# Weighted expert outputs: added to the residual rows in DRAM tile by tile, or gathered and combined after the last tile

## The chip, the cores and the metric

One core of a Trainium2 chip runs one program. The metric is the device time of one execution, in microseconds (us). TensorE is called PE here, VectorE DVE, ScalarE ACT, GpSimd POOL and SyncE SP. Each of them works through a queue of instructions in order; semaphores tie the queues together.

## The reference

One encoder layer, in float32, on 768 rows of 1024 columns (512 rows of a prompt and 256 of a sample): `x = x + mixer(rmsnorm(x))`, then `x = x + hier_moe(rmsnorm(x))`, then `y = rmsnorm_final(x)`. The mixer is two attention branches; the change doesn't touch it. The mixture of experts, cut to its core:

```python
gl = t @ w_group; gi = argmax(gl); gw = softmax(gl)[gi]        # one of 4 groups per row
tv, ti = top_k((t @ w_router)[gi], 2)                          # two of its 4 experts
tw = softmax(tv) * gw; eid = gi * 4 + ti
dense_w = sum(one_hot(eid, 16) * tw)
for e in range(16):                                            # 1024 -> 256 -> 1024
    he = silu(t @ w_exp_gate[e]) * (t @ w_exp_up[e])
    out += dense_w[:, e] * (he @ w_exp_down[e])
```

Each row is wanted by two experts, so there are 1536 pairs of a row and an expert, each with a weight.

## The kernel before, in words

Every matrix product is done in three passes: each float32 operand is split into a rounded high part (made by ACT, `..._hi`) and the rest (`..._lo`, a subtraction on DVE or POOL). The mixer fills the first 650 us or so. Then come the output product, the second norm (its rows `h2` go to the DRAM tensor `h2_rows`, the residual rows `x1` to `x1_rows`, L568 and L570), and the **routing** on DVE (L1550 to L1642): it ranks the rows of each expert and gives every pair a slot in a list of tiles of 128 rows. A table `table_u` says which row stands in each slot of each tile (a product with one-hot matrices, L982), `slots_u` in which slots the two outputs of a row will stand, `wt` the two weights of a row, and the integers in `regs` which expert a tile uses and whether it is new. There are 19 tiles with this input: 16 first tiles of an expert and 3 that repeat the expert of the tile before. POOL meanwhile makes the low parts of expert 1 (L679).

**An expert tile** `j` passes through the queues so:
- POOL gathers its 128 rows from `h2_rows` (`gather`, L663: a one-column copy into `column`, then an indirect DMA, L670).
- SP loads the expert's three weight matrices of 1 MB, chunks 0 and 1 (gate, up) and chunk 2 (down), into `e_raw`, which has two buffers, as soon as the splits have left them (`load_tile`, L537).
- ACT makes `e_hi` of the three chunks (L1213); DVE makes `e_lo` of chunks 0 and 1 (L1511), POOL that of chunk 2, all 2048 columns (`split_lo_part`, L673). Where the expert isn't new, both parts are copied from the other buffer (L1226, L1524, L690).
- PE (`tile`, L1033) turns the rows of tile j+1 (`turn_rows`, L992), computes gate and up of tile j, then the down product of tile j-1, and turns the hidden values of tile j. ACT and DVE make the hidden values in between.
- DVE copies the down product of tile j-1 from PSUM to `y_sb` (`copy_y`, L1665, two buffers), and SP stores it to the DRAM tensor `expert_rows` (`store_y`, L550). In SP's queue that store stands between the loads of chunks 0 and 1 and that of chunk 2 (L581):

```python
def tile(r, j):                       # SP, before
    load_tile(r, j + 4, (0, 1))
    store_y(r, j - 1)
    load_tile(r, j + 3, (2,))
```

Tiles 0 to 2 are written out, the following pairs are a loop of `loops` rounds, and two more tiles close it. Before the loop SP fills the last tiles of `expert_rows` with zeros (L563, 5.6 MB).

**The end**: SP reads `x1` back (L599), waits for the last stores (L603, L605); POOL then gathers, for each of the six tiles of 128 rows, two outputs per row (L717, twelve indirect DMAs); DVE, POOL and ACT multiply by `wt` and add (L1715, L722, L1314); the final norm of a tile (ACT L1310 and L1317, DVE `finish`, L1698) goes between, and SP stores the output (L608).

## Time and profile before

| | |
|---|---|
| Time, three runs | 1006.98, 1009.14, 1011.72 us; median 1009.14 |
| Span of the profiled execution | 1006.1 us; no time of its own is listed beside it, the median of the runs is 3.0 us above the span |
| PE busy | 894.9 us (89%) |
| DVE, ACT, POOL busy | 470.4 us (47%), 395.8 us (39%), 186.7 us (19%) |
| DMA moved | 140.41 MB, of it 24.61 MB from POOL's queue |
| 19 stores of a tile's outputs | 512 KB each, median 8.4 us from issue to landing |
| 19 gathers of a tile's rows | median 7.8 us from issue to landing |
| 12 gathers of the outputs at the end | median 6.1 us |
| The zero fill | 5632 KB, 22.6 us |

How to read it: the span goes from the first to the last instruction. A row of a timeline gives the start from the beginning of the span, the length, the engine, the line and the tiles written and read; in brackets stands how long the engine had idled before it and what released it. The chain of waits follows the work that ended last back to the start. A window gives busy times of one stretch. A DMA share above 1 means that the 16 DMA engines had more than one packet each under way.

### The profile page before, as it was taken

To read this page: it belongs to the slowest core of one execution; us is meant where nothing else is said; L and a number is where in the kernel's file an instruction comes from. 1 tells how busy PE (TensorE), PEld (TensorE's weight loads), DVE (VectorE), ACT (ScalarE), POOL (GpSimd) and SP (SyncE) were. 2 spreads that over 40 slices of the span, in tenths; PEclk is the share of its full clock that TensorE was granted. 3 is DMA by queue.
4 is the path that set the end of the run, shared out by engine and by line. 5 is a ranking of instruction groups with operands and counts; after the bars stand their busy time and mean duration, and the time that the engine had idled before them with its cause. 6 is when DMAs were issued, how large, how long until landed. Compare 5 with 4: busy or idle time off the path is not lost.

```text
span 1006.1 us, 13215 instructions
## 1 busy us (share of the span) xinstructions
PE 894.9 (89%) x5004; PEld 768.8 (76%) x5004; DVE 470.4 (47%) x754; ACT 395.8 (39%) x534; POOL 186.7 (19%) x124
## 2 busy tenths in 40 slices
PE   4999999999999999999999999999814999899920
PEld 4988788998788888888888888888613788788810
DVE  4411544333519523132322126622484688768638
ACT  5432444233433433324333211211530677677614
POOL 0000000001010010100000000400051476768644
PEclk9999999999999998999999999999955999999975
DMA  9231210112130321111102121691692699998775
GB/s 295 74 97 43 84 52 18 54 42 52 26 94 8 84 69 42 27 42 43 43 19 66 43 83 43 208 401 48 252 333 70 216 386 379 377 330 299 239 273 228
DMA packets 96397, 140.41 MB, mean 140 GB/s; under 512 B 4283, under 2 KB 75147, under 8 KB 96299
## 3 DMA queue, kind: packets, MB, share of 16 engines
q1 hardware_dynamic: 89276, 114.91, 33.8%
q0 software_dynamic: 7040, 24.61, 7.6%
q8 instruction: 35, 0.57, 0.2%
q10 hardware_dynamic: 32, 0.20, 0.2%
q14 instruction: 14, 0.11, 0.0%
HBM read 114.34 MB, written 25.36 MB: 139 GB/s over the span
## 4 chain that ended last, share of the span: by engine, by line
PE 78%; DVE 9%; DMA 4%; ACT 4%; issue 2%; SPq 2%; POOL 1%; ACTq 0%; POOLq 0%; DVEq 0%
PE main L777 20%; PE main L778 20%; PE main L779 20%; PE work L857 4%; PE work L823 2%; PE work L815 2%; PE work L825 2%; PE work L997 2%; DMA xg<-h_rows,column 1%; PE work L835 1%; ACT prob_t L1121 1%; DVE x L1715 1%; DMA e_raw<-in_w_exp_down 1%; DVE w_lo L1332 1%; PE work L950 1%
## 5 line engine op out<-in xcount | busy, mean ns | idle before, releaser
L777 PE MATMUL main<-ht_hi,w_hi 128*128 128x512 f32 (+1 forms) x576 | 198.5, 345 | 0.0
L778 PE MATMUL main<-ht_lo,w_hi 128*128 128x512 f32 (+1 forms) x576 | 195.6, 340 | 0.0
L779 PE MATMUL main<-ht_hi,w_lo 128*128 128x512 f32 (+1 forms) x576 | 195.2, 339 | 0.0
L1332 DVE TENSOR_TENSOR w_lo<-raw,w_hi 128x2048 fp32r<-128x2048 f32 x30 | 68.7, 2290 | 265.7 <-ACT w_hi L1065 265.7
L777 PEld LDWEIGHTS main<-ht_hi,w_hi 128*128 128x128 f32 x576 | 110.3, 192 | 19.0 <-issue 6.4
L779 PEld LDWEIGHTS main<-ht_hi,w_lo 128*128 128x128 f32 x576 | 110.2, 191 | 12.2
L778 PEld LDWEIGHTS main<-ht_lo,w_hi 128*128 128x128 f32 x576 | 110.4, 192 | 11.9
L777 PE MATMUL main<-w_hi,ht_hi 128*128 128x256 f32 (+1 forms) x304 | 102.4, 337 | 3.4 <-DVE ht_lo L1349 3.4
L778 PE MATMUL main<-w_lo,ht_hi 128*128 128x256 f32 (+1 forms) x304 | 100.8, 332 | 0.0
L779 PE MATMUL main<-w_hi,ht_lo 128*128 128x256 f32 (+1 forms) x304 | 100.7, 331 | 0.0
L1213 ACT ACTIVATE e_hi<-e_raw 128x2048 fp32r<-128x2048 f32 x48 | 90.5, 1910 | 15.2 <-DMA e_raw<-in_w_exp_down 6.8
L1511 DVE TENSOR_TENSOR e_lo<-e_raw,e_hi 128x2048 fp32r<-128x2048 f32 x31 | 71.5, 2337 | 21.4 <-ACT e_hi L1213 21.3
L777 PEld LDWEIGHTS main<-w_hi,ht_hi 128*128 128x128 f32 x304 | 67.8, 223 | 11.7 <-issue 8.5
L778 PEld LDWEIGHTS main<-w_lo,ht_hi 128*128 128x128 f32 x304 | 67.9, 223 | 2.5
L779 PEld LDWEIGHTS main<-w_hi,ht_lo 128*128 128x128 f32 x304 | 67.8, 223 | 2.5
L1065 ACT ACTIVATE w_hi<-raw 128x2048 fp32r<-128x2048 f32 x30 | 57.2, 1907 | 25.9 <-PE main L779 24.3
L685 POOL TENSOR_TENSOR e_lo<-e_raw,e_hi 128x2048 fp32r<-128x2048 f32 x13 | 61.6, 4740 | 25.5 <-ACT e_hi L1213 25.5
L777 PE MATMUL main<-e_hi,xt_hi 128*128 128x512 f32 x152 | 61.9, 407 | 0.0
L779 PE MATMUL main<-e_hi,xt_lo 128*128 128x512 f32 x152 | 60.1, 396 | 0.0
L778 PE MATMUL main<-e_lo,xt_hi 128*128 128x512 f32 x152 | 60.1, 395 | 0.0
L1142 ACT ACTIVATE blk<-main 128x768 f32<-128x768 f32 x16 | 13.0, 811 | 94.7 <-PE main L779 94.7
L1380 DVE CUSTOM_DVE_ANT_0 prob<-work,bias 128x512 f32<-128x512 f32 (+1 forms) x48 | 26.9, 598 | 39.6 <-PE work L815 39.6
(237 smaller groups left out, 1522.9 us busy)
## 6 DMA issues: line engine op xcount, KB each, us to landing
e_raw<-in_w_exp_gate SPq DMA_DIRECT2D x16, 1024.0 KB, 8.9
e_raw<-in_w_exp_up SPq DMA_DIRECT2D x16, 1024.0 KB, 9.7
e_raw<-in_w_exp_down SPq DMA_DIRECT2D x16, 1024.0 KB, 9.3
raw<-in_w_in SPq DMA_DIRECT2D x28, 512.0 KB, 5.1
expert_rows<-y_sb SPq DMA_DIRECT2D x19, 512.0 KB, 8.4
raw<-in_w_in SPq DMA_DIRECT2D x9, 1024.0 KB, 5.6
expert_rows<-y_sb SPq DMA_DIRECT2D x1, 5632.0 KB, 22.6
raw<-in_w_out SPq DMA_DIRECT2D x4, 1024.0 KB, 5.7
```

Of the source, the lines that this page charges most:

```text
L685: gp.tensor_tensor(lo, e_raw[j % 2][:, c, :], hi, ALU.subtract).then_inc(s_elo[c], 1)
L777: pe.matmul(out, s_hi, m_hi, start=(first and i == 0), stop=False)
L778: pe.matmul(out, s_hi, m_lo, start=False, stop=False)
L779: last = pe.matmul(out, s_lo, m_hi, start=False, stop=(final and i == n - 1))
L815: last = pe.matmul(ps[:, at0:at0 + S], query_columns(blk[rows, DIFF_Q[h], :], t, False), blk[rows, DIFF_K[h], s0:s0 + S], start=True, stop ...
L823: last = pe.matmul(ps[:, 0:S], q, k[:, s0:s0 + S], start=True, stop=True)
L857: last = pe.matmul(ps[:, 0:P], v, prob_t[:, u % 2, P * i:P * i + P], start=(i == 0), stop=(i == n - 1))
L1065: act.activation(w_hi[:, c % 2, :], raw[:, c % 2, :], ACT.Copy).then_inc(s_whi, 1)
L1213: act.activation(e_hi[:, par, c, :], e_raw[par][:, c, :], ACT.Copy).then_inc(s_ehi[c], 1)
L1332: dve.tensor_tensor(w_lo[:, c % 2, :], raw[:, c % 2, :], w_hi[:, c % 2, :], ALU.subtract).then_inc(s_wlo, 1)
L1380: last = dve.tensor_tensor_reduce(prob[:, i, 512 * c:512 * c + S], ps[:, 512 * c:512 * c + S], b[:, at0:at0 + S], 1.0, LOWEST, ALU.add, AL ...
L1511: dve.tensor_tensor(e_lo[:, par, c, :], e_raw[par][:, c, :], e_hi[:, par, c, :], ALU.subtract).then_inc(s_elo[c], 1)
```

## The change

- The DRAM tensor `expert_rows`, its zero fill, the 19 stores by SP, the twelve gathers and the weighted sums at the end go away.
- A new table `w_table` holds the weight of every slot. Its one-hot factors are multiplied by `wt` on DVE, and PE computes it with 12 products of 128x128 by 128x32 in float32, behind `turn_rows(0, 0)`.
- `table_u` now also names the rows for empty slots: spare rows 768 to 895 which `h2_rows` and `x1_rows` get; one more DVE instruction stands in front of the first gather. Two stores of 512 KB fill the spare rows.
- `copy_y` moves from DVE to ACT and scales by the slot's weight.
- POOL issues `scatter(r, j)`: an indirect DMA that adds the tile's 128 rows to `x1_rows` in DRAM. It waits for `y_sb`, for the row numbers (a one-column copy `aim` on DVE) and for the scatter of the tile before to have landed. In the loop it stands behind `gather(j + 2)` and `split_lo_part(j, 2)` as `scatter(j - 2)`.
- POOL's share of the low part of chunk 2 falls to 1280 columns; DVE makes the other 768, behind `aim`.
- At the end POOL waits for the last scatter, SP reads `x1` back, and only the norm is left.

The diff, cut to its core:

```diff
+POOL_COLS = 1280
...
-    h2_dram = nc.dram_tensor("h2_rows", [T, D], F32)
-    x1_dram = nc.dram_tensor("x1_rows", [T, D], F32)
-    y_dram = nc.dram_tensor("expert_rows", [(E + OV_MAX) * P, D], F32)
+    h2_dram = nc.dram_tensor("h2_rows", [ROWS, D], F32)
+    x1_dram = nc.dram_tensor("x1_rows", [ROWS, D], F32)
...
             def tile(r, j):
                 load_tile(r, j + 4, (0, 1))
-                store_y(r, j - 1)
                 load_tile(r, j + 3, (2,))
...
+            sp.wait_ge(s_summed, 1)
             for t in range(NT):
-                sp.dma_start(x1[:, t, :], x1_dram.ap()[P * t:P * t + P, :]).then_inc(s_x1back, 16)
-            for j in range(2, 5):
-                store_y(loops, j)
-            sp.wait_ge(s_yout[0], loops * 16 + 16 * 3)
-            sp.sem_inc(s_ystored, 1)
-            sp.wait_ge(s_yout[1], loops * 16 + 16 * 2)
-            sp.sem_inc(s_ystored, 1)
+                sp.dma_start(x1[:, t, :], x1_dram.ap()[P * t:P * t + P, :]).then_inc(s_x1back[t], 16)
...
+            def scatter(r, j):
+
+                gp.wait_ge(s_y, r * 2 + (j + 1))
+                gp.wait_ge(s_goal, r * 2 + (j + 1))
+                if late(r, j, 1):
+                    gp.wait_ge(s_yout[(j - 1) % 2], r * 16 + 16 * ((j - 1) // 2 + 1))
+                else:
+                    gp.wait_ge(s_x1out, 16 * NT)
+                    gp.wait_ge(s_fill, 16 * 2)
+                gp.sem_inc(s_scatters, 1)
+                gp.indirect_dma_start(x1_dram.ap(), bass.IndirectOffsetOnAxis(ap=goal[:, j % 2:j % 2 + 1], axis=0),
+                                      y_sb[:, j % 2, :], None, compute_op=ALU.add).then_inc(s_yout[j % 2], 16)
...
             split_lo_part(0, 2, 2)
+            scatter(0, 0)
             with gp.Fori(0, loops) as r:
                 for j in (3, 4):
                     gather(r, j + 2)
                     split_lo_part(r, j, 2)
+                    scatter(r, j - 2)
             split_lo_part(loops, 3, 2)
+            scatter(loops, 1)
             split_lo_part(loops, 4, 2)
-
-            gp.wait_ge(s_ystored, 2)
-            for t in range(NT):
-                for k in range(2):
-                    gp.indirect_dma_start(yg[:, t, k, :], None, y_dram.ap(),
-                                          bass.IndirectOffsetOnAxis(ap=slots_u[:, 0, k, t:t + 1], axis=0)).then_inc(s_yg[t], 16)
...
+            for j in (2, 3, 4):
+                scatter(loops, j)
+            gp.wait_ge(s_yout[0], loops * 16 + 16 * 3)
+            gp.sem_inc(s_summed, 1)
...
+            for i in range(2 * NT):
+                k, t = divmod(i, NT)
+                last = pe.matmul(main[1][:, 0:TILES_PAD], hot_slot_f[:, k, t, :], hot_w[:, k, t, :],
+                                 start=(i == 0), stop=(i == 2 * NT - 1))
+            last.then_inc(s_wmat, 1)
...
+            def copy_y(r, j):
+
+                act.wait_ge(s_dn, r * 2 + (j + 1))
...
+                if late(r, j, 2):
+                    act.wait_ge(s_yout[j % 2], r * 16 + 16 * (j // 2))
+                act.activation(y_sb[:, j % 2, :], main[1][:, :], ACT.Copy,
+                               scale=w_table[:, bass.ds(r * 2 + j, 1)]).then_inc(s_y, 1)
...
                 split_expert(r, j + 2, (0, 1))
+                if late(r, j, 1):
+                    copy_y(r, j - 1)
                 hidden_hi(r, j)
...
             def tile(r, j):
                 rows_lo(r, j + 1)
                 hidden(r, j)
                 split_expert(r, j + 2, (0, 1))
+                hidden_lo(r, j)
                 if late(r, j, 1):
-                    copy_y(r, j - 1)
-                hidden_lo(r, j)
+                    aim(r, j - 1)
+                    split_expert(r, j + 1, (2,))
```

## Rows read from the trace of the kernel before

**Rows 1.** The page: the chain that ended last, by engine.

```profile
PE 78%; DVE 9%; DMA 4%; ACT 4%; issue 2%; SPq 2%; POOL 1%; ACTq 0%; POOLq 0%; DVEq 0%
```

**Rows 2.** Windows: length; busy PE, PEld, DVE, ACT, POOL; clock, DMA share, GB/s.

```profile
805.00:830.00 25.00, 24.49 (x119) 20.27 (x118) 21.19 (x19) 17.57 (x17) 19.48 (x7) 1.00 1.06 386
...
855.00:880.00 25.00, 21.57 (x98) 17.64 (x97) 19.64 (x18) 17.21 (x14) 19.64 (x7) 0.93 1.06 377
...
930.00:955.00 25.00, 25.00 (x123) 20.84 (x122) 16.22 (x18) 16.48 (x14) 14.99 (x6) 1.00 0.70 236
```

**Rows 3.** Chain of waits, 840 to 876 us: start, length, what.

```profile
845.62 9.31 DMA e_raw<-in_w_exp_down
...
861.59 2.25 POOL column L667
...
864.61 9.49 DMA xg<-h_rows,column
874.23 1.97 PE work L997 x8
```

**Rows 4.** Timeline of POOL: start, length, instruction, [idle before it <- releaser].

```profile
857.02 4.62 POOL L685 TENSOR_TENSOR e_lo<-e_raw,e_hi 128x2048 fp32r<-128x2048 f32 x1 [3.01 <-ACT e_hi L1213]
...
867.99 4.59 POOL L685 TENSOR_TENSOR e_lo<-e_raw,e_hi 128x2048 fp32r<-128x2048 f32 x1 [0.55 <-ACT e_hi L1213]
...
904.14 2.85 POOL L670 DMA_INDIRECT xg<-h_rows,column  x1 [0.79 <-POOL column L667]
...
953.63 4.61 POOL L685 TENSOR_TENSOR e_lo<-e_raw,e_hi 128x2048 fp32r<-128x2048 f32 x1 [3.40 <-ACT e_hi L1213]
...
971.90 0.94 POOL L717 DMA_INDIRECT yg<-expert_rows,slots_u  x1 [0.30 <-issue]
```

**Rows 5.** Timeline of ACT.

```profile
938.52 0.39 ACT L1273 ACTIVATE tanh_g<-main 128x256 f32<-128x256 f32 x1 [1.72 <-PE main L779]
...
944.99 1.02 ACT L1266 ACTIVATE xt_hi<-work 128x1024 fp32r<-128x1024 f32 x1
947.82 0.38 ACT L1273 ACTIVATE tanh_g<-main 128x256 f32<-128x256 f32 x1 [1.81 <-PE main L779]
...
977.35 1.06 ACT L1310 ACTIVATE junk<-x 128x1024 f32<-128x1024 f32 x1 [17.84 <-DVE x L1715]
...
999.64 0.20 ACT L1317 ACTIVATE ss<-ss 128x1 f32<-128x1 f32 x1 [3.05 <-DVE ss L1703]
...
1001.51 0.20 ACT L1317 ACTIVATE ss<-ss 128x1 f32<-128x1 f32 x1 [0.42 <-DVE ss L1703]
```

**Rows 6.** Timeline of DVE.

```profile
871.29 5.65 DVE L1511 TENSOR_TENSOR e_lo<-e_raw,e_hi 128x2048 fp32r<-128x2048 f32 x2 [0.50 <-ACT e_hi L1213]
...
941.25 4.50 DVE L1511 TENSOR_TENSOR e_lo<-e_raw,e_hi 128x2048 fp32r<-128x2048 f32 x2 [1.44 <-ACT e_hi L1213]
945.66 1.22 DVE L1671 COPY y_sb<-main 128x1024 f32<-128x1024 f32 x1
...
948.78 0.42 DVE L1658 SCALAR_TENSOR_TENSOR he<-he,main 128x256 f32<-128x256 f32 x1
...
981.23 1.28 DVE L1705 SCALAR_TENSOR_TENSOR x<-x,ss,gain 128x1024 f32<-128x1024 f32 x1 [0.27 <-ACT ss L1317]
...
1001.74 1.28 DVE L1705 SCALAR_TENSOR_TENSOR x<-x,ss,gain 128x1024 f32<-128x1024 f32 x1 [0.27 <-ACT ss L1317]
```

**Rows 7.** Chain of waits, routing stage, first gather, last store.

```profile
742.67 4.50 DVE sel L1559
...
765.45 4.24 DMA xg<-h_rows,column
...
965.04 2.63 DMA expert_rows<-y_sb
```

**Rows 8.** Timeline of PE before the first expert tile.

```profile
761.57 1.46 PE L982 MATMUL main<-hot_tile,hot_slot 128*128 128x32 f32 x6 [0.19 <-DVE hot_slot L1618]
...
774.24 1.94 PE L997 MATMUL work<-ident,xg 128*128 128x128 f32 x8 [2.53 <-DVE xt_lo L1646]
```

More of the change, by code:

```diff
@@ L413, in build @@
         s_x1out = sem("s_x1out")
-        s_x1back = sem("s_x1back")
-        s_scaled = sem("s_scaled")
-        s_added = sem("s_added")
+        s_hot_w = sem("s_hot_w")
+        s_wmat = sem("s_wmat")
+        s_wtab = sem("s_wtab")
+        s_goal = sem("s_goal")
         s_fill = sem("s_fill")
-        s_ystored = sem("s_ystored")
+        s_summed = sem("s_summed")
+        s_scatters = sem("s_scatters")
         s_gain3 = sem("s_gain3")
-        s_yg = [sem(f"s_yg{t}") for t in range(NT)]
-        s_comb = sem("s_comb")
+        s_x1back = [sem(f"s_x1back{t}") for t in range(NT)]
         s_v3 = sem("s_v3")
@@ L562, in _ @@
             sp.wait_ge(s_gps, 4)
-            sp.dma_start(y_dram.ap().rearrange("(n p) d -> p n d", p=P)[:, E:, :],
-                         y_sb[:, 0, :].unsqueeze(1).broadcast_to([P, OV_MAX, D])).then_inc(s_fill, 16)
+            for rows in (h2_dram, x1_dram):
+                sp.dma_start(rows.ap()[T:ROWS, :], y_sb[:, 0, :]).then_inc(s_fill, 16)
             for t in range(NT):
@@ L668, in gather @@
                 gp.wait_ge(s_column, r * 2 + (j + 1))
+                if not late(r, j, 1):
+                    gp.wait_ge(s_fill, 16 * 2)
                 gp.sem_inc(s_gathers, 1)
@@ L1505, in split_expert, with split, columns @@
                 par = j % 2
-                def split(c):
-                    if late(r, j, SET + 1):
-                        dve.wait_ge(s_elo[c], r * 2 + j)
+                def split(c, cols):
+                    if late(r, j, 1):
+                        dve.wait_ge(s_elo[c], split_count(r, j, c))
                     dve.wait_ge(s_ehi[c], r * 2 + (j + 1))
-                    dve.tensor_tensor(e_lo[:, par, c, :], e_raw[par][:, c, :], e_hi[:, par, c, :], ALU.subtract).then_inc(s_elo[c], 1)
+                    dve.tensor_tensor(e_lo[:, par, c, cols], e_raw[par][:, c, cols], e_hi[:, par, c, cols],
+                                      ALU.subtract).then_inc(s_elo[c], 1)
+                def columns(c):
+                    return slice(0, 2048) if c < 2 else slice(POOL_COLS, 2048)
+                if not late(r, j, 1):
+                    split(2, slice(0, POOL_COLS))
                 if not late(r, j, SET + 1):
                     for c in chunks:
-                        split(c)
+                        split(c, columns(c))
                     return
@@ L1574, in _ @@
             totals = main[1][:, 96:192].rearrange("p (t e) -> p t e", t=NT)
-            before = r96[:, 5, :, :]
+            before = r96[:, 4, :, :]
             rt(dve.memset(before[:, 0, :], 0.0))
@@ L1632, in _ @@
             dve.wait_ge(s_table, 1)
-            dve.tensor_copy(table_u[:, :], main[1][:, 512:512 + TILES_PAD]).then_inc(s_tab, 1)
+            listed = main[1][:, 512:512 + TILES_PAD]
+            rt(dve.tensor_scalar(pads[:, :], listed, 0.0, small[:, C_PAD:C_PAD + 1], ALU.is_equal, ALU.mult))
+            dve.scalar_tensor_tensor(table_u[:, :], listed, -1.0, pads[:, :], ALU.add, ALU.add).then_inc(s_tab, 1)
             dve.wait_ge(s_rta, 2)
@@ L1641, in _ @@
             rt(dve.tensor_tensor(wt[:, 1, :], wt[:, 0, :], value(5), ALU.mult))
+            for k in range(2):
+                dve.tensor_tensor(hot_w[:, k, :, :], hot_w[:, k, :, :], over(wt[:, k, :], [P, NT, TILES_PAD], 2),
+                                  ALU.mult).then_inc(s_hot_w, 1)
+            split_expert(0, 1, (2,))
             def rows_lo(r, j):
@@ L1689, in _ @@
             hidden(loops, 3)
-            copy_y(loops, 2)
+            aim(loops, 2)
             hidden_lo(loops, 3)
+            split_expert(loops, 4, (2,))
             hidden(loops, 4)
-            copy_y(loops, 3)
+            aim(loops, 3)
             hidden_lo(loops, 4)
-            copy_y(loops, 4)
-            def finish(t):
+            aim(loops, 4)
+            dve.wait_ge(s_gain3, 16)
+            for t in range(NT):
                 r = ss[:, 2, t:t + 1]
@@ L1762 @@
     small[:, C_EXTRA:C_EXTRA + SET] = -P * np.arange(1, SET + 1)
-    small[:, C_TOKEN:C_TOKEN + NT] = P * np.arange(NT)[None, :] + i[:, None]
+    small[:, C_TOKEN:C_TOKEN + NT] = P * np.arange(NT)[None, :] + i[:, None] + 1
+    small[:, C_PAD] = T + 1 + i
     names = ["x_prompt", "x_sample", "rel_bias", "norm_mix", "w_in", "lam_q1", "lam_k1", "lam_q2",
```

115 lines of the change are left out of this document (51 added, 64 removed).

## The prediction, made before the changed kernel was run

> **What bounds the kernel now.** I read the page's chain of waits first: 78% of it is PE [rows 1]. The change can only save where PE is not the chain, so the views after that are those of the expert tiles and of the end. The windows show three regimes [rows 2]. From 805 to 880 us the DMA engines have more than one packet each under way (share 1.06) at 377 to 386 GB/s, the highest rates among the expert windows, while PE still runs nearly full. From 930 to 955 us the DMA share is 0.70 and PE is busy all the time at the full clock. Behind that lies the end without PE.
>
> In the saturated stretch PE finally stops. The chain there [rows 3] runs: the load of a third weight chunk lands after 9.31 us; POOL, which had idled 3.01 us for the high part made from it [rows 4], splits it in 4.62 us; only then comes the gather standing behind it in POOL's queue, 2.25 us for its column and 9.49 us to land; PE resumes at 874.23. A saturated DMA system therefore reaches PE through POOL's order. A tile costs PE 9.30 us where nothing is late (tanh of one tile at 938.52, of the next at 947.82 [rows 5]). ACT idles 1.81 us there, DVE 1.44 us [rows 5, 6].
>
> The last tile's outputs leave for DRAM at 965.04 [rows 7], and the span ends at 1006.1: 41 us of storing, gathering, summing and normalising without PE.
>
> **The end.** I rebuild it step by step. POOL starts the low part of the last third chunk at 953.63 [rows 4]. ACT now has a copy of 128x1024 in front of it, priced as the like instruction on a PSUM tile, 1.02 us [rows 5]; 0.3 of it fall into idle time, so +0.7. POOL does 1280 of 2048 columns: 4.61 x 0.625 = 2.88. DVE's 768 columns take 4.50/2 x 0.375 = 0.84 [rows 6] and may hold POOL up: half of it, 0.4. The scatter of tile 2 of the closing round thus goes out at 953.63 + 0.7 + 2.88 + 0.4 = 957.6. Its outputs are long there, and those of the last two tiles come while the chain runs. Then three scatters follow each other, each waiting for the one before to land.
>
> No accumulating DMA is in this trace. Lower bound: issue on POOL (0.94 [rows 4]) plus a plain store of the same 512 KB into an idle system (2.63 [rows 7]), 3.6 us. Upper bound: a gather of that size in the saturated stretch, 9.5 us [rows 3]. The nearest row is the first gather, also indirect, also 512 KB, on an idle system: 4.24 us [rows 7]. An accumulate must read its destination as well; the twelve gathers at the end follow each other every 0.30 + 0.94 = 1.24 us [rows 4], so I add 1.25 for a second read: 5.5 us. With 0.3 to hand over, three make 17.4, and the last sum lands at 975.0.
>
> SP then reads six tiles back; the first lands after 0.3 + 3.3 (the gather's 4.24 without its issue). The norm of the first tile takes from 977.35 to 981.23 + 1.28, or 5.2 us; the next five follow at the spacing of the last two roots, 1001.51 - 999.64 = 1.87, or 9.4; from the end of the last scaling, 1001.74 + 1.28, to the end of the span are 3.1 [rows 5, 6]. The end is 975.0 + 3.6 + 5.2 + 9.4 + 3.1 = 996.3: **9.8 us less**. With the bounds of a scatter, three links move it by -5.7 to +12.
>
> **The routing.** POOL's three splits of expert 1 keep a small two-input instruction of DVE waiting each; the third costs 4.50 us on the chain [rows 7]. It shrinks to 0.625: -1.7. The added table instruction in front of the first gather is like its neighbours, 0.2. The twelve products for the weights stand behind the first turn, where PE idles 2.53 us for DVE [rows 8]. The nearest price is the list of slots, six products in 1.46 us, so 2.9 for twelve; they are unrounded float32, and at twice that they would take 5.8. What sticks out is 0.4 to 3.3; as they also keep PE from idling, and it ran at the lower clock in that hole, I take 0.7. DVE's new products of one-hots and weights, and its 768 columns for tile 1, lie beside the first gather's 4.24 us; if they outgrow it, each microsecond counts. Sum: **-0.8**, bounds -2 to +2.5.
>
> **The expert tiles.** SP loses the store from its loop, so the third chunk's load is asked for sooner. I cost that at nothing, as the engines below are full in the stretch where it matters; the zero fill runs beside the output product, and its removal is worth nothing either. ACT gets 1.02 us per tile and has 1.81 idle. DVE gives 1.22 away [rows 6] and gets 0.84 and a one-column copy: no change. SP's and POOL's queues: the scatter's issue, 0.94 to 2.85 us as the gather's [rows 4], comes in front of the next gather, the shorter split gives 1.74 back. Behind POOL's new wait for the previous scatter stands the next gather; a scatter has a whole tile of 9.3 us to land, so at 5.5 it doesn't bind. ACT's copy also waits for the scatter two tiles back, in front of the high part of the hidden values: not binding under the same condition.
>
> What is left is the transfer. A stored tile becomes an added one: 512 KB more read per tile in a system that is full. Up to the gather that stops PE, some five stores fall into the saturated stretch (50 us at 9.3 to 11 us). At the 1.25 us from above that is 6.25 later; less the 1.74 that POOL is through sooner: **+4.5**. Below, what PE loses in that window, 25.00 - 21.57 = 3.4 us at a mean clock of 0.93 [rows 2], could vanish instead: -4; above, all ten scatters of a longer stretch count: +12.5.
>
> The row only shows what one read of this size costs; whether a second takes time of its own it doesn't show. The Trainium skill has a rule against this change (Collectives: The Full Stack, the part on why a reduce-scatter is half of an all-gather): an add in the DMA engines reads two sources on the same ring, and so moves its bytes at about half the rate of a copy. No run here shows that yet. By it every scatter counts twice; were the second read free, the tiles would come out 6.25 better.
>
> Sum: -9.8 - 0.8 + 4.5 = **-6.1 us**. The profiled execution would have a span of 1000.0; with the 3.0 us by which the median of the runs lies above it, **1003.0 us**.
>
> **The rivals.** *The double read eats the gain.* The saturated stretch gets longer with each scatter, and PE pays for all ten: 10 x 1.25 = 12.5 in place of 4.5, so -9.8 - 0.8 + 12.5 = +1.9: 1011.0. For it: the share of 1.06, with no reserve; against it: later experts repeat, and from 930 us there is reserve again [rows 2]. This is the case in which the Trainium skill's rule acts in full.
>
> *DVE is locked out (slower).* POOL's 1280 and DVE's 768 columns now become ready at the same moment. The trace shows that the two engines exclude each other: with POOL in a split from 867.99 to 872.58, DVE's two splits begun at 871.29 took 5.65 us, not 4.50, just the rest of POOL's [rows 4, 6]; and a small instruction took 4.50 in the routing [rows 7]. The Trainium skill says the same (SBUF — State Buffer, Who interferes with whom); the trace agrees. If POOL starts first, DVE waits up to 2.9 us, with 1.4 idle to lose [rows 6]: 1.5 us per tile, over some ten tiles outside the saturated stretch 15 us, so -6.1 + 15 = +8.9: 1018. It decides if DVE regularly reaches its share after the high part is ready. By the rows it gets there at 941.25 + 4.50 + 0.5 = 946.2; ACT is through when its next instruction starts, at 944.99 [rows 5], so with the copy at 946.0. That is level; in its favour DVE only had to wait for this high part.
>
> *The add is free.* A scatter at 3.9 us (5.5 less 1.25 and a little) saves 4.8 more at the end, and the tiles gain 3 (the stall shrinks, as POOL is through sooner and SP is free): -9.8 - 4.8 - 0.8 - 3 = -18.4, 990.7. Against it: a second read must happen somewhere.
>
> **How the numbers follow.** About 0.5% (5 us) is what a measurement of this kernel can tell from no change; faster means below 1004.1, slower above 1014.2. The forecast has 0.41, with its own range 997 to 1009; the eaten gain 0.28, the lock-out 0.17, the free add 0.14. The forecast falls below 1004.1 in some 0.29 of 0.41, the free add always, the eaten gain hardly: faster 0.44. The eaten gain is mostly within the bound, 0.20 of 0.28, with 0.12 of the forecast and 0.01 of the lock-out: same 0.33. Slower 0.23. The range 991 to 1018 cuts off half of the free add and half of the lock-out, some 0.16.
>
> **What would show it.** Right: three scatters in a row behind the last split, each some 5.5 us, first tile of the norm at about 978 us, 18 us from there to the end; a DMA share at or above 1 for longer than before and PE's stop around 870 us grown by some 4 us; the third small instruction of the routing at 2.8 us. Wrong: scatters at 8 us or more, on which POOL waits in every tile (then gathers are late and the end saves nothing), a gap of PE in every tile with DVE's 768 columns lengthened (lock-out), or no stop of PE at all (free add).

## The result: slower by 1.3%, and the profile after

The changed kernel takes 1023.31 us (median of 1022.63, 1018.23, 1023.99 and 1030.05), the kernel before 1009.80 in the runs beside it: a ratio of 1.0127, with an interval of 1.0091 to 1.0162. The forecast was 1003.0, the range 991 to 1018.

The profiled execution has a span of 1020.7 us, 14.6 more than before. Two marks that both timelines have divide this difference by stage:

| mark | before | after | the stage that ends there |
|---|---|---|---|
| PE begins the third turn of rows | 784.51 | 790.65 | routing, first tiles: +6.1 |
| the last down product's copy begins (DVE before, ACT after) | 963.65 | 987.96 | expert tiles: +18.2 |
| end of the span | 1006.1 | 1020.7 | end: -9.7 |

**The end** came out as long as forecast. The chain of waits there, start, length and what:

```profile
980.75 6.53 DMA x_rows<-y_sb,goal
...
988.06 5.82 DMA x_rows<-y_sb,goal
...
994.73 5.95 DMA x_rows<-y_sb,goal
...
1000.80 3.59 DMA x<-x_rows
...
1004.41 1.15 ACT junk L1338 x2
```

The last three scatters follow each other with 0.8 us between a landing and the next issue, the first read of `x1` takes 3.59 us, and 16.3 us of norms are left. Before, 42.5 us lay between the last copy and the end; now it is 32.7.

**The expert tiles** lost twice that gain. The page's chain of waits by engine [rows 1] now has less PE and more DMA:

```profile
PE 69%; DMA 10%; DVE 7%; ACT 6%; issue 4%; SPq 2%; POOL 1%; ACTq 0%; POOLq 0%; DVEq 0%
```

The windows of [rows 2], with the same columns:

```profile
805.00:830.00 25.00, 22.09 (x101) 18.14 (x100) 17.11 (x18) 16.45 (x16) 20.55 (x10) 0.93 1.04 324
...
855.00:880.00 25.00, 22.09 (x101) 17.90 (x100) 16.59 (x17) 17.28 (x16) 19.52 (x10) 0.93 1.07 344
...
930.00:955.00 25.00, 22.56 (x101) 18.84 (x102) 14.41 (x19) 16.30 (x15) 12.48 (x9) 0.86 0.81 237
```

The DMA engines are as busy as before (share 1.07, then 1.06), but move 344 GB/s in place of 377. PE lacks 2.4 to 2.9 us of 25 in all three windows; before, that held for the middle one alone. What a lack looks like, in the chain around 821 us:

```profile
812.60 8.93 DMA xg<-h_rows,column
...
821.64 1.09 PE work L998 x8
...
825.22 0.43 PE main L778
...
827.07 0.23 PE main L778
```

PE waits 2.9 us for a late gather; then its products take 0.43 us for some 4 us, at the lower of the clock's two levels (granted 0.51 from 822.6 to 826), before they are back at 0.23 (granted 1.00 from 827). That turn came 12.37 us after the one before, the next one 10.94 us later, in place of 9.3 each: a wait of 2.9 us costs 4.7. From 785 to 990 us PE waited for gathers seven times, 12.0 us in all; before, from 785 to 965, three times and 4.1 (total, times, longest):

```profile
PE work L998 <- DMA xg<-h_rows,column: 12.0, 7, 2.9
```

```profile
PE work L997 <- DMA xg<-h_rows,column: 4.1, 3, 2.8
```

POOL, from which gathers come, with the names of [rows 4]; the brackets again hold the idle time and its releaser:

```profile
852.44 2.98 POOL L695 DMA_INDIRECT x_rows<-y_sb,goal  x1 [1.74 <-DMA x_rows<-y_sb,goal]
854.85 2.45 POOL L653 COPY column<-table_u 128x1 uint32 x1
...
858.09 0.99 POOL L658 DMA_INDIRECT xg<-h_rows,column  x1 [0.79 <-POOL column L653]
859.12 2.96 POOL L669 TENSOR_TENSOR e_lo<-e_raw,e_hi 128x1280 fp32r<-128x1280 f32 x1
...
863.87 3.46 POOL L695 DMA_INDIRECT x_rows<-y_sb,goal  x1 [1.79 <-DMA x_rows<-y_sb,goal]
```

One round of POOL takes 11.4 us here, PE's tile 9.3. Three things are to be seen: POOL waits for the scatter before to land (five times and 8.3 us in all up to the end, where a sixth wait of 5.1 us makes it 13.4); the scatter's issue takes 3 us here (1.60 in the median of all 19); and the copy of one column behind it is nearly as long, 2.45 us for an instruction that takes 0.18 to 0.2 where nothing holds it up. Which of them costs PE its time, the rows don't tell.

DVE's 768 columns, on which the rival of a lock-out rested, mostly go first and are short; three of the seventeen from 800 us on take 3.35 to 3.74 us, two of them in repeated tiles, as the 3.45 here:

```profile
858.06 1.02 DVE L1534 TENSOR_TENSOR e_lo<-e_raw,e_hi 128x768 fp32r<-128x768 f32 x1 [0.39 <-ACT e_hi L1225]
...
925.31 3.45 DVE L1554 CAST e_lo<-e_lo 128x768 fp32r<-128x768 f32 x1 [0.44 <-ACT e_hi L1238]
```

**The routing** was to be 0.8 us shorter. DVE's timeline there [rows 7]:

```profile
731.07 11.08 DVE L1534 TENSOR_TENSOR e_lo<-e_raw,e_hi 128x1280 fp32r<-128x1280 f32 x4 [7.12 <-ACT e_hi L1225]
...
742.59 3.95 DVE L1573 TENSOR_TENSOR r<-lg,r 128x24 f32<-128x24 f32 x1
746.57 2.80 DVE L1574 SCALAR_TENSOR_TENSOR r<-r,small 128x24 f32<-128x24 f32 x1
```

DVE's first split of expert 0 is now the 1280 columns of its third chunk, for which it idles 7.12 us; the four splits then run in one go to 742. Before, it did the three chunks as they came and was through at 732.8. The next stage, on PE [rows 8], shows the twelve weight products (24 instructions) between the first two turns, 5.17 us long:

```profile
773.30 1.97 PE L998 MATMUL work<-ident,xg 128*128 128x128 f32 x8 [7.07 <-DMA xg<-h_rows,column]
775.06 5.17 PE L1049 MATMUL main<-hot_w,hot_slot 128*128 128x32 f32 x24
780.04 1.95 PE L998 MATMUL work<-ident,xg 128*128 128x128 f32 x8
```

### The profile page after: what moved, and what is told of

Same layout as the page of the kernel before. It is cut to its first block, busy times and chain, and to the rows that moved or that the text cites. A ratio compares the mean times of both kernels' runs of the same rounds, so it can differ in the third digit from the quotient of the medians.

```text
span 1020.7 us, 13444 instructions
## 1 busy us (share of the span) xinstructions
PE 904.8 (89%) x5028; PEld 776.6 (76%) x5028; DVE 454.9 (45%) x768; ACT 411.7 (40%) x550; POOL 178.2 (17%) x128
## 3 DMA queue, kind: packets, MB, share of 16 engines
HBM read 108.05 MB, written 20.64 MB: 126 GB/s over the span
## 4 chain that ended last, share of the span: by engine, by line
PE 69%; DMA 10%; DVE 7%; ACT 6%; issue 4%; SPq 2%; POOL 1%; ACTq 0%; POOLq 0%; DVEq 0%
PE main L778 18%; PE main L779 17%; PE main L780 17%; DMA x_rows<-y_sb,goal 5%; PE work L858 4%; DMA xg<-h_rows,column 2%; PE work L824 2%; PE work L816 2%; DMA e_raw<-in_w_exp_up 2%; PE work L826 2%; SPq L536 2%; DVE e_lo L1534 1%; PE work L836 1%; ACT e_hi L1225 1%; ACT prob_t L1133 1%
## 5 line engine op out<-in xcount | busy, mean ns | idle before, releaser
L779 PEld LDWEIGHTS main<-ht_lo,w_hi 128*128 128x128 f32 x576 | 110.0, 191 | 11.8
L1534 DVE TENSOR_TENSOR e_lo<-e_raw,e_hi 128x2048 fp32r<-128x2048 f32 (+2 forms) x47 | 91.6, 1972 | 41.5 <-ACT e_hi L1225 37.8
L669 POOL TENSOR_TENSOR e_lo<-e_raw,e_hi 128x1280 fp32r<-128x1280 f32 (+1 forms) x17 | 62.0, 3654 | 111.2 <-DVE e_lo L1534 85.7
L1077 ACT ACTIVATE w_hi<-raw 128x2048 fp32r<-128x2048 f32 x30 | 57.2, 1907 | 25.9 <-PE main L780 24.2
L779 PE MATMUL main<-e_lo,xt_hi 128*128 128x512 f32 x152 | 62.2, 409 | 0.0
## 6 DMA issues: line engine op xcount, KB each, us to landing
e_raw<-in_w_exp_up SPq DMA_DIRECT2D x16, 1024.0 KB, 12.7
```

Source lines behind the costliest of these rows:

```text
L669: gp.tensor_tensor(lo, e_raw[j % 2][:, c, cols], hi, ALU.subtract).then_inc(s_elo[c], 1)
L779: pe.matmul(out, s_hi, m_lo, start=False, stop=False)
L1077: act.activation(w_hi[:, c % 2, :], raw[:, c % 2, :], ACT.Copy).then_inc(s_whi, 1)
L1534: dve.tensor_tensor(e_lo[:, par, c, cols], e_raw[par][:, c, cols], e_hi[:, par, c, cols], ALU.subtract).then_inc(s_elo[c], 1)
```

## The experiments

In the table, "tiles" is the time from PE's first turn of rows to its nineteenth in the profiled execution, "end" from there to the end of the span. Tiles vary from one execution to the next: e3 changes nothing there, and yet has 186.8 us where the changed kernel has 190.3. So single differences of tiles under 5 us show nothing by themselves. The column also holds the weight products between the first two turns (6.7 us from turn to turn after the change, 4.5 before), so some 2 us of a difference to the kernel before belong to the routing. The ratios to the kernel before, from all runs beside each version, decide (0.0010 of a ratio is 1 us). The changed kernel itself has only four runs, 1018 to 1030 us; the intervals of e3, e4, e5, e6, e8, e10, e14 and e15 overlap with its own, so what each of these gains or loses against it is uncertain by some 4 us and rests on the traces as well.

| run | median us | ratio to before (interval) | tiles | end |
|---|---|---|---|---|
| before | 1009.8 | 1 | 171.4 | 64.9 |
| after | 1023.3 | 1.0127 (1.0091 to 1.0162) | 190.3 | 57.1 |
| e1 plain | 1007.5 | 0.9971 (0.9957 to 0.9984) | 183.2 | 49.9 |
| e2 no transfer | 992.2 | 0.9817 (0.9799 to 0.9834) | 166.9 | 45.8 |
| e3 order | 1019.9 | 1.0096 (1.0079 to 1.0113) | 186.8 | 57.9 |
| e4 weights later | 1021.7 | 1.0116 (1.0091 to 1.0141) | 185.7 | 57.2 |
| e5 scatter before split | 1023.5 | 1.0116 (1.0092 to 1.0140) | 199.6 | 52.9 |
| e6 gather first | 1024.6 | 1.0128 (1.0098 to 1.0158) | 192.3 | 57.5 |
| e7 before, gather first | 1009.2 | 0.9989 (0.9968 to 1.0009) | 171.6 | 65.0 |
| e8 two targets | 1017.6 | 1.0069 (1.0044 to 1.0094) | 185.7 | 54.3 |
| e9 plain, gather first | 1011.9 | 1.0017 (0.9995 to 1.0040) | 185.5 | 49.7 |
| e10 two targets, gather first | 1020.7 | 1.0101 (1.0069 to 1.0133) | 190.9 | 51.2 |
| e11 plain by SP | 997.8 | 0.9889 (0.9854 to 0.9923) | 171.8 | 50.0 |
| e12 1920 columns on POOL | 1031.2 | 1.0207 (1.0182 to 1.0232) | 193.3 | 59.1 |
| e13 issue only | 1005.7 | 0.9969 (0.9944 to 0.9993) | 181.3 | 50.1 |
| e14 640 columns on POOL | 1018.2 | 1.0079 (1.0051 to 1.0107) | 190.2 | 55.6 |
| e15 combined | 1016.3 | 1.0069 (1.0046 to 1.0093) | 189.4 | 55.8 |
| e16 plain, columns by DVE | 1001.1 | 0.9909 (0.9882 to 0.9936) | 173.4 | 49.9 |
| e17 combined, columns by DVE | 1011.6 | 1.0030 (1.0015 to 1.0044) | 183.4 | 56.0 |
| e18 before, columns by DVE | 1009.6 | 0.9997 (0.9980 to 1.0013) | 170.5 | 65.2 |

### What the second read costs: e1 and e2

```diff
 # e1
-                                      y_sb[:, j % 2, :], None, compute_op=ALU.add).then_inc(s_yout[j % 2], 16)
+                                      y_sb[:, j % 2, :], None).then_inc(s_yout[j % 2], 16)
 # e2
-                gp.indirect_dma_start(x1_dram.ap(), ...
+                gp.sem_inc(s_yout[j % 2], 16)
```

> The scatter writes instead of adding (the add is left out, so the result lacks residual and one of two expert outputs; the second read of 512 KB per tile is gone, bytes written, order and waits are the same). Theory A, the second read costs the tiles: the expert tiles lose 10 us or more of the 18.2 us that they took longer than before, the end loses three times about 1.8 us (a scatter 4.1 instead of 5.9), together 1023.3 -> about 1007; a scatter inside the loop lands in 6 us instead of 8.4 and POOL waits for the scatter before for under 3 us instead of 13.4. Theory B, the order in POOL's queue and the shared columns cost the tiles: the tiles stay within 4 us of what they are, only the end gains its 5: about 1016 to 1018.

> The scatter's DMA is left out (its semaphore is raised by POOL itself, so nothing is added to the residual rows); all else stays, the waits for the copies and row numbers too. Theory A, transfers and waits for them cost the tiles: all 18.2 us of the tiles come back and perhaps some of the stop that the kernel before already had, and the end loses its three scatters (18 us): 1023.3 - 18 - 18 = about 987. Theory B, queue order and shared columns: PE still waits some 8 us or more for gathers between 785 and 990 us, only the end's 18 us go and a few of issue time: about 1002.

The add alone is worth 0.0156 of the ratio, 15.8 us: more than the whole loss. Its place is told by the ends: 57.1 us after, 49.9 in e1, so 7.2 of it lie there and 8.6 before it, in the profiles 7.1 of them in the tiles. The last scatter of e1 lands in 3.31 us, that of the changed kernel in 5.95. Both expectations of e1 were too simple: A's total came, but its tiles stay 11.8 us above the kernel before, and POOL's wait for scatters is gone altogether. In e2 the tiles even fall below the kernel before, so what is left of the loss hangs on the scatter as well.

The page's row on POOL's DMA queue (packets, MB, share of the 16 engines' span) gives the price of one add. Changed kernel, e1, e2:

```profile
q0 software_dynamic: 8048, 28.29, 10.8%
```

```profile
q0 software_dynamic: 8048, 28.29, 8.2%
```

```profile
q0 software_dynamic: 5312, 18.32, 5.8%
```

The shares of their spans are 110.2, 82.4 and 57.4 us of all 16 engines. The queue also holds the gathers; if they take as long in all three, 19 plain scatters take 25.0 us, 1.32 each, and 19 adds 52.8, 2.78 each: the add takes 1.46 us more of all engines, though the bytes of the row are the same. The pages also list the same 108.05 MB as read from HBM with adds and without, so a second read is not seen as bytes: what is measured is the time of adding, and I call it the second read's below. The window of e1 shows it as a rate:

```profile
855.00:880.00 25.00, 22.39 (x111) 18.35 (x110) 17.61 (x20) 18.68 (x17) 17.99 (x11) 1.00 1.05 384
```

384 GB/s at a share of 1.05, where the adds left 344 at 1.07. An add takes 2.1 times a plain write. The Trainium skill (Collectives: The Full Stack, the part on why a reduce-scatter is half of an all-gather) has the add of a reduce-scatter move its bytes at about half the rate of a copy, as it reads two sources; the trace agrees for an add of this kernel, with its 2.1.

### The routing: e3 and e4

```diff
 # e3
-                if not late(r, j, 1):
-                    split(2, slice(0, POOL_COLS))
                 if not late(r, j, SET + 1):
                     for c in chunks:
+                        if c == 2 and not late(r, j, 1):
+                            split(2, slice(0, POOL_COLS))
                         split(c, columns(c))
 # e4
                 if late(r, j, 1):
                     down(r, j - 1)
+                else:
+                    weight_table()
                 turn_hidden(r, j)
```

> DVE's 1280 columns of expert 0's third chunk are put behind chunks 0 and 1 again instead of in front of them. If the order of the splits is what delayed the first gather, DVE no longer idles 7 us there, the gather is issued at about 765.5 instead of 768.97 and all behind it comes 3.5 us sooner: about 1019.8. If the delay came from the routing's own instructions, or if DVE and POOL exclude each other there whatever the order, the gather stays at 768 or later: 1023.

> The twelve products of the weight table stand behind gate and up of tile 0 (where PE waits for the hidden values) instead of behind the first turn; their one-hot matrix lies in other memory so that it lives long enough. If they stick out as the trace suggests, the second turn starts 2.3 us or more sooner (780.0 -> 777.7 or less) and the total falls by 2 to 6 us: 1018 to 1021. If PE would have idled there anyway for DVE and ACT, nothing changes: 1023.

The order of the splits is the larger part: 1019.9, 3.4 us less by the medians, and in the trace 4.1 us less from the end of the second norm to the first turn (45.3 against 49.4). DVE's timeline of e3:

```profile
730.59 2.36 DVE L1534 TENSOR_TENSOR e_lo<-e_raw,e_hi 128x1280 fp32r<-128x1280 f32 x2 [0.59 <-ACT e_hi L1225]
...
742.72 2.88 DVE L1589 TENSOR_TENSOR sel<-lg,r 128x96 f32<-128x96 f32 x1
```

The splits follow their chunks again, the third locked instruction takes 2.88 us (4.50 before [rows 7]), and the first turn starts at 768.61, 1.1 us sooner than before the change. The weight products are worth less, 1.6 us by the medians, with intervals that overlap. PE's timeline of e4 says why:

```profile
787.97 2.76 PE L1052 MATMUL main<-hot_w,hot_slot 128*128 128x32 f32 x24
...
790.82 1.04 PE L998 MATMUL work<-ident,xg 128*128 128x128 f32 x8
```

Behind gate and up they are shorter (2.76 us), but the third turn still stands 15.8 us behind the first one (774.98), against 17.4 after the change and 14.8 before it: they cover only part of a gap.

### POOL's order: e5, e6, e7, e9

```diff
 # e5
                     gather(r, j + 2)
+                    scatter(r, j - 2)
                     split_lo_part(r, j, 2)
-                    scatter(r, j - 2)
 # e6 (e7: the same move in the kernel before; e9: e6 and e1)
                     gather(r, j + 2)
-                    split_lo_part(r, j, 2)
+                    split_lo_part(r, j - 1, 2)
                     scatter(r, j - 2)
```

> POOL's scatter of tile j-2 stands in front of the split of tile j instead of behind it; nothing else changes. Theory B, POOL's order: the scatter's issue (1.6 us) and its wait for the scatter before (13.4 us in all) then fall into the time in which POOL waits for the split's high part anyway, the next gather comes 2 to 4 us sooner, and most of the 12.0 us that PE waits for gathers goes: 1023.3 -> about 1013. Theory A, the load of the second read alone: the transfers are as many and as long, the total stays within 3 us of 1023.

> The gather of tile j+2 is moved in front of the split of tile j-1 (it stood behind it and behind a scatter); the order of splits and scatters is kept. Theory B: the gather is then issued when its buffer comes free, up to 11 us sooner than now; the 12.0 us of PE's waits for gathers go, with the slow clock behind each: 12 to 18 us less, 1005 to 1011. Theory A: the bytes are the limit; the wait only moves to the next late thing (weights: PE waiting for the low parts or the hidden values), and the total stays above 1017.

> The kernel before the change with the same move of the gather. It has 4.1 us of PE waits for gathers between 780 and 965 us and a stop of some 5 us with slow clock behind it: if these come from POOL's order too, 1010 -> 1002 to 1006, and the fair comparison for the kernel with scatters and early gathers is this one. If its gathers are late for the load only, 1010 stays.

> Both at once: the scatter writes without adding (the add is left out), and the gather stands in front of the split as in e6. From the first turn to the nineteenth PE took 171.4 us before the change, 190.3 after it, 183.2 with plain scatters, 192.3 with early gathers. If the 11.8 us that plain scatters keep over the kernel before are POOL's order, and the load hid that in e6, the two together give 172 to 176 us and a total of 997 to 1001. If the order does nothing here either: 183 us and 1007.

None of the four is faster than the kernel without the move. In e5 the scatter, now in front of the split, stops POOL seven times and 47.2 us in all until DVE has made its row numbers, and the split waits behind it. In e6 PE no longer waits for gathers; its waits there (us, times, longest) are

```profile
PE main L779 <- DVE he_lo L1699: 16.1, 9, 2.4
PE main L779 <- POOL e_lo L669: 2.8, 2, 2.1
```

The wait moved. I took that for theory A's victory, until e9, in which the reads are gone and PE still waits 15.6 us for DVE's `he_lo`. Its group of DVE's splits (busy us, mean ns of one):

```profile
L1535 DVE TENSOR_TENSOR e_lo<-e_raw,e_hi 128x2048 fp32r<-128x2048 f32 x28 | 93.4, 3377 | 12.6 <-ACT e_hi L1226 7.7 <-issue 4.9
```

In e1 the mean is 2294 ns. The moved gather lets POOL's split fall beside DVE's two splits of a tile, which then take 30 us more in all. So the move of the gather gives with one hand and takes with the other, and neither move tests POOL's order by itself; my expectation of e9 was wrong.

### The chain of scatters: e8 and e10

```diff
+    x1_odd = nc.dram_tensor("x1_odd", [ROWS, D], F32)
...
-                if late(r, j, 1):
-                    gp.wait_ge(s_yout[(j - 1) % 2], r * 16 + 16 * ((j - 1) // 2 + 1))
+                if late(r, j, 2):
+                    gp.wait_ge(s_yout[j % 2], r * 16 + 16 * (j // 2))
...
-                gp.indirect_dma_start(x1_dram.ap(), bass.IndirectOffsetOnAxis(
+                gp.indirect_dma_start((x1_dram, x1_odd)[j % 2].ap(), bass.IndirectOffsetOnAxis(
```

> Tiles with odd numbers are added into a second tensor of rows, filled with zeros early (its final addition is left out, so their outputs are missing from the result); a scatter then waits only for the one two tiles back. Adds, bytes, and the order in POOL's queue stay. If the chain of scatters, each waiting on POOL for the one before, holds the gathers back, the 13.4 us of that wait go and the tiles lose 5 us or more; the end loses about 5 (the last scatter starts with its own outputs at 989.8 instead of 994.7): 1023.3 -> about 1012. If the wait costs only the end: about 1018.

> e8 and e6 together: odd tiles are added into a second tensor (its final addition is left out), so a scatter waits only for the one two tiles back, and the gather stands in front of the split. All adds and their second reads stay. If the bytes of the adds are the limit, the tiles stay at 184 us or more (e8 had 185.6) and the total at about 1017. If the waits on POOL (for the scatter before, and in front of the gather) are the limit, the tiles fall to 180 or less and the total to 1011 or less.

Without its wait for the scatter before, e8 is 5.8 us faster by the ratio, in total what the second expectation had for the end alone; but the end gives only 2.8 of it (57.1 to 54.3), so some 3 lie before it, with 8.3 us of waiting gone from POOL there. At most, the wait was a minor limit of the tiles; 3 us are within what four and six runs leave open. e10, with the gather moved as well, gains nothing more: its tiles stay above 184 us, as the first expectation had it, but its total is above the 1017.

### Who issues the scatter: e11 and e13

```diff
 # e11: SP stores, POOL issues nothing
                 load_tile(r, j + 4, (0, 1))
+                store_y(r, j - 1)
                 load_tile(r, j + 3, (2,))
...
-                    scatter(r, j - 2)
 # e13: e11, with POOL's scatter(r, j - 2) kept for 16 columns
+                gp.indirect_dma_start(few_dram.ap(), bass.IndirectOffsetOnAxis(ap=goal[:, j % 2:j % 2 + 1], axis=0),
+                                      y_sb[:, j % 2, 0:16], None).then_inc(s_few[j % 2], 16)
```

> Everything of the change stays (weights, ACT's copy, shared columns, no gathers at the end) but the outputs: SP stores them plainly to rows of their own at the place in its queue that it had before, and POOL issues no scatter (the add into the residual rows is left out). The bytes written are those of e1. If what plain scatters cost beyond the load is that POOL issues them, the tiles take 171 to 175 us, as before the change, and the total is about 997. If it lies in the parts that stay (ACT's copy, the columns shared by POOL and DVE), the tiles take about 183 us, and the total is about 1003, as the end has no row of scatters.

> As e11 (SP stores the outputs plainly to rows of their own, the add into the residual rows is left out), but POOL also issues, at the scatter's old place, a plain scatter of 16 of the 1024 columns: its issue is that of 128 rows, its transfer a 64th. First turn to nineteenth: e11 171.8 us, e1 183.2. If POOL's time costs the tiles, they take 179 us or more and the total is 1004 or more. If the transfer in POOL's DMA queue, in front of the gather's, costs them, they take 175 or less and the total is about 999.

This pair found the second cause. With the same bytes stored by SP the tiles are those of the kernel before (171.8 us), so ACT's copy, the weights and the shared columns cost them nothing that these runs can tell. A scatter of a 64th of the bytes beside it brings 0.0080 of the ratio back, 8.1 us, and the tiles to 181.3; the whole transfer in POOL's queue (e1) adds only 0.0002. It is what POOL does for the scatter, not the bytes in its queue. But an issue takes 1.0 us. POOL and DVE in e11:

```profile
855.32 0.19 POOL L668 COPY column<-table_u 128x1 uint32 x1
855.86 2.29 DVE L1545 TENSOR_TENSOR e_lo<-e_raw,e_hi 128x2048 fp32r<-128x2048 f32 x1 [1.38 <-ACT e_hi L1236]
856.29 2.70 POOL L673 DMA_INDIRECT xg<-h_rows,column  x1 [0.79 <-POOL column L668]
```

and in e13:

```profile
858.38 1.00 POOL L712 DMA_INDIRECT few_columns<-y_sb,goal  x1 [0.16 <-issue]
858.72 4.53 DVE L1554 TENSOR_TENSOR e_lo<-e_raw,e_hi 128x2048 fp32r<-128x2048 f32 x2 [1.37 <-ACT e_hi L1244]
859.40 1.69 POOL L670 COPY column<-table_u 128x1 uint32 x1
861.88 2.23 POOL L675 DMA_INDIRECT xg<-h_rows,column  x1 [0.79 <-POOL column L670]
```

In e11 the copy follows POOL's split at once and is through before DVE's split begins. In e13 DVE begins while POOL issues, and POOL's copy of one column lasts until DVE's first split (2.29 us) is over, and the gather's issue waits out the second one. POOL's round, from one gather's issue to the next, becomes 9.27 us (852.61 to 861.88), which is PE's 9.3.

### The shared columns: e12 and e14

```diff
-POOL_COLS = 1280
+POOL_COLS = 1920          # e12;  640 in e14
```

> POOL makes 1920 of 2048 columns of the third low part instead of 1280, DVE 128 instead of 768; the adds stay. If DVE and POOL, which become ready together, cost the tiles by keeping each other out, the tiles lose 3 us or more of their 190.3. If the load is the limit, the tiles change by less than 3 us, or get longer by up to 5, as a split holds POOL 4.4 us instead of 3; the end, where the last split stands on the chain, gets about 1 us longer. Total then 1023 to 1029.

> POOL makes 640 columns of the third low part instead of 1280, DVE 1408; the adds stay, the result is the reference's. If POOL's round of a tile is a limit beside the load (split 3.3, scatter 1.6, copy 1.7, gather 2.2 and gaps make 9.8 us in 847 to 858), it gets 1.5 us shorter and the tiles lose 4 us or more of 190.3: total 1015 to 1019. If only the load counts, they stay within 3 us: 1021 to 1026. If DVE becomes the limit instead (0.8 us more per tile), they get longer.

More columns on POOL make it slower by 8 us, fewer make it faster by 4.8. Neither shows in the tiles beyond what varies (193.3 and 190.2 us against 190.3): e14's tiles did what its theory of the load had, its total what the theory of POOL's round had, and e12's total is above its range. The rival of DVE kept out of its columns falls too: with 128 columns on DVE in place of 768 the tiles don't get shorter. The profiles place the differences elsewhere. In the end they are 2.0 us more and 1.5 less, and in the routing it is the instruction of DVE that waits out POOL's last split of expert 1, 2.80 us after the change. In e12 and in e14:

```profile
748.68 4.15 DVE L1574 SCALAR_TENSOR_TENSOR r<-r,small 128x24 f32<-128x24 f32 x1
```

```profile
746.01 1.46 DVE L1574 SCALAR_TENSOR_TENSOR r<-r,small 128x24 f32<-128x24 f32 x1
```

That is 1.35 us more and 1.34 less: the routing's term of the prediction, at work in both directions. In e14's tiles POOL waits 14.8 us for scatters to land, where it waited 8.3, so part of what its splits give back goes into that wait.

### Row numbers by DVE, and the best version: e15 to e18

```diff
 # e15: e3, e4 and e14 together
 # e16 (e1), e17 (e15), e18 (before), each with:
-                gp.tensor_copy(column[:, j % 2:j % 2 + 1], table_u[:, bass.ds(r * 2 + j, 1)]).then_inc(s_column, 1)
...
             def tile(r, j):                       # DVE
                 rows_lo(r, j + 1)
+                set_column(r, j + 3)
```

> The whole change with three repairs: the order of expert 0's splits (e3, measured -3.4), the weight products behind gate and up of tile 0 (e4, -1.6), 640 columns on POOL (e14). The sum without e14 is 1023.3 - 3.4 - 1.6 = 1018; with e14's 4 to 8 us, if POOL's round counts, 1010 to 1014, about the kernel before. If the second read alone set the tiles, 1018 or a little more. None of the theories expects it below 1008.

> As e1 (the scatter writes plainly, the add is left out), but the one-column copy of row numbers in front of each gather is made by DVE, a tile earlier, in place of POOL. If the copy that DVE's split locks out (1.7 to 2.4 us in place of 0.2, and 0.8 of hand-over behind it) is what POOL's issue costs the tiles, POOL's round falls from 9.3 to about 7 us and first turn to nineteenth from 183.2 to 172 to 176: total 996 to 1000. If POOL's round is a limit for another reason, or only the transfer counts, they stay above 180 and the total at 1004 or more.

> e15 (the whole change with its three repairs, the adds stay) and the row numbers by DVE. e15 took 189.4 us from the first turn to the nineteenth and 1016.3 in all. If the load of the second read is a limit by itself, the tiles fall little, to 183 to 188: 1010 to 1015. If POOL's round was the last limit, they fall to 178 or less: 1005 or less.

> The kernel before with the row numbers by DVE (and one more wait that keeps an order, on a semaphore raised long before). Its own copies were locked out around its stop of PE (2.24 us at 861.59 and 872.53); 171.4 us from the first turn to the nineteenth. If these cost PE's stop, the tiles fall to 166 to 169 and the total from 1010 to 1005 to 1008; if its load alone stops PE, nothing changes.

e16 settles the copy, with the hand-over of 0.8 us behind it: with DVE making the row numbers (0.14 us each), the tiles of plain scatters fall from 183.2 to 173.4 and the ratio by 0.0062, 6.3 of the 8.1 us. POOL's timeline of e16:

```profile
811.67 1.00 POOL L694 DMA_INDIRECT x_rows<-y_sb,goal  x1 [0.15 <-issue]
812.97 2.92 POOL L657 DMA_INDIRECT xg<-h_rows,column  x1 [0.30 <-issue]
```

The gather's issue begins 1.3 us after the scatter's, where e13 took 3.5. With adds (e17 against e15) the same repair brings 0.0039, and the tiles stay at 183.4: with adds something else holds them. In e17 POOL's idle time in front of scatters is still led by

```profile
  DMA x_rows<-y_sb,goal: 15.5, 6
```

The repairs add up to less than their parts (e3, e4 and e14 gave 3.4, 1.6 and 5.1 us by the medians, together in e15 7.0), though all of these are differences from the same four runs. e17 is the best version with adds, 0.0097 of the ratio (9.8 us) below the change as it was, and still behind the kernel before by 0.0030 (0.0015 to 0.0044). The kernel before gains nothing by the same repair (e18). No version that adds beats it; those that do (e1, e2, e11, e13, e16) leave the add out.

## Why the prediction was wrong, step by step

**What bounds the kernel**: right. The saturated stretch, which now lasts to some 930 us (DMA share 1.01 from 920 to 933), was the place where most of the tiles' time was lost, and a late gather the main way it reached PE: 12.0 us of waiting, before 4.1.

**The end, -9.8**: measured -9.7. The mechanism was right, three scatters in a row; that the number is right to 0.1 us is luck. The last sum lands 12.7 us behind the start of the last copy (forecast 11.4), as a scatter takes 5.8 to 6.5 us (5.5) and the hand-over 0.8 (0.3); the first read takes 3.59 (3.6), and the norms, 16.3 us long (17.7), make up for it. The size of the second read was off inside it: alone on the DMA engines a plain scatter takes 3.31 us (e1) and an add 5.95, so the add costs 2.6 per link, not 1.25, some 0.6 of which may be the longer issue; the plain part, which I had taken as 4.24, is 0.9 shorter.

**The routing, -0.8**: measured +6.1, of which 0.7 had come about before the routing began. The sentence on DVE's columns missed that the diff also moves DVE's split of expert 0's third chunk to the front of the other two. That costs some 3.4 us (e3); once it is undone, the term that I had forecast is there: the third locked instruction takes 2.88 us (forecast 2.8). The weight products were priced rightly at 2.9 to 5.8 (they took 5.17), but 0.7 was the wrong value to take of what sticks out; some 2.6 did, and 1.6 came back in e4.

**The expert tiles, +4.5**: measured +18.2, beyond even the upper bound of 12.5. The step that failed is the sentence that let the shorter split pay for the scatter's issue ("the shorter split gives 1.74 back"): the sum takes the 1.74 off and puts the issue, named as 0.94 to 2.85, at nothing. It counted POOL's instructions by their own lengths and left out the copy that stands between scatter and gather: 0.19 us where it follows the split at once, often 1.7 to 2.9 where a DMA issue in front of it lets DVE begin a split (e13, and after the change). In place of -1.74 this order costs 8.1 us with plain writes (e11 to e13), and 6.3 of them go when the copy goes (e16).

The second read's term, 6.25, was closer: 8.6 us by e1's ratio, 7.1 by its profile. A read takes 1.46 us of all engines. The 1.25 I had for it lies near that by luck, as it was the spacing of gathers that POOL issued one behind the other. Five scatters at 1.46 would be 7.3, the nine or so from 805 to 905 us 13; which of them PE pays for the runs don't show.

What I called not binding, POOL's wait for the scatter before, took 8.3 us in the tiles, as scatters landed in 8.4 us in the median and not in 5.5; it is worth at most some 3 us there (e8). The steps overlap; along the path e11, e13, e1, after, the ratio grows by 8.1, 0.2 and 15.8 us, 7.2 of the last in the end.

**The rivals.** *The double read eats the gain* had the right mechanism and, by e1, two thirds of its price (8.6 of the 12.5), and would have been the better forecast, though 1011.0 is still 12 us short: it lacked POOL's copy and the routing. *DVE is locked out* had the right mechanism and the wrong victim: DVE's columns mostly went first, in 0.96 to 1.02 us, and POOL's one-column copy was the one kept out, by DVE's two large splits. *The add is free* is refuted by the 1.46 us. And the sign hung on the read alone: with plain writes in place of the adds, the change as it stands is 0.3% faster than the kernel before (e1).

**What stays open**: what makes up the other 1.8 of the 8.1 us of POOL's order, and how e17's remaining 12 us of tiles divide between the read's load and POOL's wait for scatters; no run took the wait away there.

## What to carry to other kernels

Price a DMA that adds by its time on all DMA engines, twice that of a plain write here, and take it for every tile of the stretch in which they are full as the upper bound (some 13 us here, of which 7 to 9 came). An instruction put between two others of POOL costs what they then come to stand beside: look at what DVE does in the microsecond that follows, and give one-column copies to DVE. And read a diff's small reorderings of a start-up stage as carefully as the loop: one reordering there cost some 3.4 us.

## What the runs showed of the hardware that I had not expected

- An indirect DMA that adds is issued in 1.60 us in the median, a plain one of the same 128 rows in 1.00 (e1).
- DMA issues on POOL are stretched beside DVE's splits like its computing instructions: the scatter from 1.60 to 3.46 us, the gather from 0.99 to 2.9. The Trainium skill (SBUF — State Buffer, SBUF: two separate sides, the note on how DVE blocks a DMA of GpSimd's queue) says that GpSimd cannot write descriptors while DVE runs an operation in a two-port mode and so holds their common port. In e13 the gather's issue ends at 864.11 us, 0.9 behind DVE's two subtractions (863.25); those are operations with two inputs in SBUF, of which the note doesn't speak.
- A split of 640 columns on POOL lasts 3.0 us in the median in e14, one of 1280 after the change 3.5. The shortest of 640 takes 1.53 us; most others begin together with DVE's 1408 columns (1.62 us), so about half of their time is waiting.
